# Borders between phases worked token group by token group, in a two-layer recurrent diffusion step

### What is the reference?

```python
def rmsnorm(x, g):
    y = xf * lax.rsqrt(jnp.mean(xf * xf, axis=-1, keepdims=True) + EPS)
    return (y * g).astype(x.dtype)

def conv_ffn(xn, w_in, conv_w, conv_b, w_out, rows):
    a, v = _split(xn @ w_in, (D_FF, D_FF))
    a = dwconv_grid(a, conv_w, rows)          # context tokens: dwconv_seq(a, conv_w[1])
    h = jax.nn.gelu(a + conv_b) * v
    return h @ w_out

def trunk_layer(x, mod, l, p, init, rows):
    shift1, scale1, gate1, shift2, scale2, gate2 = jnp.split(mod[:, None, :], 6, axis=-1)
    xn = rmsnorm(x, p['norm_mix_pre'][l]) * (1.0 + scale1) + shift1
    y, new = even_mixer(...) if l % 2 == 0 else odd_mixer(...)      # each ends in ... @ w_out
    x = x + gate1 * rmsnorm(y, p['norm_mix_post'][l])
    xn = rmsnorm(x, p['norm_ffn_pre'][l]) * (1.0 + scale2) + shift2
    y = conv_ffn(xn, ...)
    x = x + gate2 * rmsnorm(y, p['norm_ffn_post'][l])
    return x, new
```

### What was edited?

There are four weight slots, so that four blocks are at hand. The last four blocks of an output projection, and the first four of the phase behind a border, are worked token group by token group; the small matmuls of the norms stand between their matmuls. Sums of squares come from squares on ScalarE, added up over the tiles by GpSimd (norm of the product) or VectorE (norm of the residual sum), and from three 128x1 matmuls. The feed-forward order is a, v, down of the pair before, a, v; in the last pair a, a, v, v, down, down, with tiles of its own for the last `hh` and `hl`. GpSimd clears the pads and `y`. The gate logits of the odd layer stand in the border ahead of it, and the loop over its heads is unrolled. Memory is laid out anew for that.

```diff
+SLOTS = 4
+        hl_last = sb("hl_last", [128, 2, T], f32r, scope=ffn_scope)
+        hh_last = sb("hh_last", [128, 2, T], f32r, scope=ffn_scope)
+        TOTAL, POST, PRE = 2, 3, 1
+        POSTS, PRES = (0, 1, 3), (2, 4, 5)
 # GpSimd
+            def add_square(g, last):
+                q = done["units"] % 2
+                done["units"] += 1
+                pool.wait_ge(sq_full, made.next(sq_full))
+                link(nc.gpsimd.tensor_tensor(ssq[:, tg(g)], ssq[:, tg(g)], sq[q], ALU.add), sq_free)
+                if last:
+                    nc.gpsimd.memset(tickp[:, :], 0.0).then_inc(group_summed, 1)
+            def ffn_sums(followed):
+                for g in range(3):
+                    for i in range(KT):
+                        pool.wait_ge(sq_full, made.next(sq_full))
+                        if i:
+                            link(nc.gpsimd.tensor_tensor(xt[:, 0, tg(g)], xt[:, 0, tg(g)], xt[:, i, tg(g)], ALU.add))
+                    nc.gpsimd.memset(tickp[:, :], 0.0).then_inc(group_summed, 1)
...
 # TensorE
+            def over_features(norm, squares):
+                pe.wait_ge(std_ready, n.before(std_ready))
+                n.next(std_ready)
+                for c in range(3):
+                    last = mm(mb[TOTAL][:, 4 * norm + c:4 * norm + c + 1], squares[:, c * CH:(c + 1) * CH], ones[:, 0:1])
+                last.then_inc(gram_full, 1)
+            def boundary_out(columns):
+                norm_banks_free()
+                project_heads(slot())
+                for _ in range(3):
+                    project_all(slot())
+                by_groups({(1, 0): {4: sum_post(0, ssq)}, (1, 1): {0: scale(0)},
+                           (2, 0): {2: sum_pre(0), 5: scale(2), 7: sum_post(1, ssq)}, (2, 1): {2: scale(1)}}, False)
+                head = {(0, 0): {4: sum_post(2, ssq)}, (0, 1): {0: scale(3), 5: sum_pre(1)}, (0, 2): {0: scale(4)},
+                        (1, 1): {7: sum_pre(2)}, (1, 2): {3: scale(5)}}
+                for j, at in enumerate(columns):
+                    head.setdefault(at, {})[KT] = lambda j=j: ada(j)
+                by_groups(head, True)
+            def boundary_odd():
...
+                down_last(True)
+                by_groups({(0, 1): {5: sum_pre(1)}, (0, 2): {0: scale(4)}, (1, 1): {7: sum_pre(2)}, (1, 2): {3: scale(5)},
+                           (2, 1): {KT: lambda: logits(0)}, (2, 2): {KT: lambda: logits(1)}}, True)
             def ffn(layer):
-                for j in range(1, 4):
+                def pair():
+                    block(0)
+                    block(1)
+                    down()
+                    block(2)
+                    block(3)
+                with n.loop(pe, f"pe.ffn{layer}", 4):
+                    pair()
+                    pair()
+                pair()
+                for j in range(4):
+                    block(j)
+                down()
 # ScalarE
+            def half_squares(g, half):
+                act.wait_ge(x_half, n.next(x_half))
+                four = slice(4 * half, 4 * half + 4)
+                fn(xt[:, four, tg(g)], y[:, four, tg(g)], ACT.Square).then_inc(half_squared, 1)
+            def boundary_out(layer, x_source, stores):
...
+                for b in range(4):
+                    head(2, b)
+                gelu(0)
+                upper(0)
+                gelu(1)
+                upper(1)
...
-            boundary(project_out(), a["x"], 0, 1)
-            boundary(ffn(0), x_saved_dram, 1, 0)
+            load_heads()
+            boundary_out(0, a["x"], 256)
+            ffn(0)
+            boundary_odd()
 # VectorE
+            def tree(g):
+                dve.wait_ge(half_squared, n.next(half_squared, 2))
+                for w in (4, 2, 1):
+                    link(v.tensor_tensor(xt[:, 0:w, tg(g)], xt[:, 0:w, tg(g)], xt[:, w:2 * w, tg(g)], ALU.add),
+                         tree_ready if w == 1 else dve_order)
+            def last_groups():
+                tree(1)
+                post_scale(2)
+                pre_norm(1)
+                post_add(2, 0)
+                lower(1, 0)
+                lower(1, 1)
+                post_add(2, 1)
+                lower(1, 2)
+                lower(1, 3)
+                tree(2)
+                pre_norm(2)
+                for q in range(4):
+                    lower(2, q)
...
 # order of the feed-forward blocks
-    for p in range(FP):
-        blocks.append(a_(2 * p))
+    for p in range(FP - 1):
+        blocks += [a_(2 * p), v_(2 * p)]
         if p:
             blocks += down(p - 1)
-        blocks += [v_(2 * p), a_(2 * p + 1), v_(2 * p + 1)]
-    return blocks + down(FP - 1)
+        blocks += [a_(2 * p + 1), v_(2 * p + 1)]
+    p = FP - 1
+    return blocks + [a_(2 * p), a_(2 * p + 1), v_(2 * p), v_(2 * p + 1)] + down(p - 1) + down(p)
```

More of the change, by code:

```diff
@@ L71 @@
                'ss_ready': 1,
[L72 to L100, removed]
+               'w_used0': 1,
+               'w_used1': 1,
+               'w_used2': 1,
+               'w_used3': 1},
  'act.ret': {'act_order': 6,
@@ L286 @@
               'pj_free2': 4,
[L287 to L305, removed]
+              'w_ready0': 1,
+              'w_ready1': 1,
+              'w_ready2': 1,
+              'w_ready3': 1},
  'pe.ret': {'ada_loaded': 64,
@@ L531, in build @@
         sb("under_vt", [128, NC * DVG], scope=odd)
+        sb("to_cc", [128, 72], scope=odd)
+        oq = sb("oq", [128, T], scope=odd)
+        ok = sb("ok", [128, T], scope=odd)
+        ov = sb("ov", [128, 2, T], scope=odd)
+        w2 = ada_w[0:48, 0:4 * DK]
+        w2s = ada_w[0:48, 4 * DK:5 * DK]
+        la = [ov[:, d, :] for d in range(2)]
+        la_first = [og[:, :, :].rearrange("p c n -> p (c n)")[:, d * T:(d + 1) * T] for d in range(2)]
         odd.close()
@@ L702, in _, with splits @@
-            split(0)
-            split(1)
-            with made.loop(pool, "pool.split", NBLK // 2 - 1):
-                for s in range(2):
-                    split(s)
+                nc.gpsimd.tensor_tensor(wl[s][:, :], raw[r][:, :], wh[s][:, :].bitcast(f32), ALU.subtract).then_inc(w_ready[s], 1)
+            def splits(turns):
+                first = done["blocks"]
+                with made.loop(pool, "pool.split", turns):
+                    for i in range(SLOTS):
+                        split(first + i)
+                done["blocks"] += SLOTS * turns
@@ new lines, in ffn_sums @@
+            def ffn_sums(followed):
+                for g in range(3):
+                    for i in range(KT):
[3 more added lines that the diff above has]
+                    nc.gpsimd.memset(tickp[:, :], 0.0).then_inc(group_summed, 1)
+                if followed:
+                    split()
+                    split()
@@ L711, in _ @@
+            for n in range(SLOTS):
+                split()
+            splits(8)
+            split()
+            out_sums(256, 6)
+            splits(16)
+            ffn_sums(True)
+            splits(6)
+            split()
+            out_sums(384, 12)
+            splits(15)
+            split()
+            split()
+            ffn_sums(False)
+            assert done["blocks"] == NBLK, done
         @block.tensor
@@ L774, in project_all, with unit, by_groups @@
                     project(s, c)
+            def unit(s, g, u, between, fresh):
+                c = u % 3
+                if g == 0:
+                    pe.wait_ge(w_ready[s], n.next(w_ready[s]))
+                pe.wait_ge(pj_free[c], n.before(pj_free[c]))
+                n.next(pj_free[c])
+                at = slice(g * TG, (g + 1) * TG)
+                for k in range(KT):
+                    if k in between:
+                        between[k]()
+                    if fresh and k % 2 == 0:
+                        pe.wait_ge(xl_ready, n.next(xl_ready))
+                    w = slice(k * 128, (k + 1) * 128)
+                    last = exact(pj[c][:, 0:TG], wh[s][:, w], wl[s][:, w], xh[:, k, at], xl[:, k, at], k == 0, k == KT - 1)
+                last.then_inc(w_used[s] if g == 2 else pj_full[c], 1)
+                if KT in between:
+                    between[KT]()
+            def by_groups(between, fresh):
+                slots = [slot() for _ in range(4)]
+                for u in range(12):
+                    g, b = u // 4, u % 4
+                    unit(slots[b], g, u, between.get((g, b), {}), fresh and b == 0)
             def claim(i):
@@ new lines, in over_features, with over_tokens @@
+            def over_features(norm, squares):
+                pe.wait_ge(std_ready, n.before(std_ready))
+                n.next(std_ready)
+                for c in range(3):
+                    last = mm(mb[TOTAL][:, 4 * norm + c:4 * norm + c + 1], squares[:, c * CH:(c + 1) * CH], ones[:, 0:1])
+                last.then_inc(gram_full, 1)
+            def over_tokens(norm):
+                i = POST if norm in POSTS else PRE
+                pe.wait_ge(rstd_ready, n.next(rstd_ready))
```

(255 more changed lines are left out.)

945 lines of the change are left out of this document (460 added, 485 removed), and 17 rows, old and new, of the table PER.

### Where does the old version spend its time?

One profiled execution on the slowest core, in us unless ns is written; L12 is line 12 of the kernel. 1 busy time (PEld: TensorE's weight loads), 2 busy tenths in 40 slices (PEclk: granted clock), 3 DMA queues, 4 the chain that ended last, 5 costly groups with the idle time before them and its releaser, 6 DMA issues. The chain is left out here.

```text
span 3732.7 us, 49419 instructions
## 1 busy us (share of the span) xinstructions
PE 3382.5 (91%) x19579; PEld 3292.2 (88%) x19579; DVE 1904.4 (51%) x2395; ACT 793.5 (21%) x1513; POOL 990.9 (27%) x435
## 2 busy tenths in 40 slices
PE   8799998987989999999987988888698999999995
PEld 8788888986989999999987877777697999999995
DVE  1333332222275666566566233434337776777775
ACT  1433332112141111111112332333214111111110
POOL 1112111112223333333330211111122434434430
PEclk8899999988999999999998988989899999999997
DMA  4111111122312111111222001101231111111112
GB/s 164 41 47 55 57 57 57 54 70 94 107 69 71 59 56 56 67 67 59 75 85 79 33 26 39 41 25 41 81 113 41 40 45 39 39 45 39 40 38 102
DMA packets 86089, 225.58 MB, mean 60 GB/s; under 512 B 8000, under 2 KB 45120, under 8 KB 85872
## 3 DMA queue, kind: packets, MB, share of 16 engines
q1 hardware_dynamic: 44064, 163.16, 12.5%
q10 hardware_dynamic: 41936, 61.17, 4.7%
HBM read 193.89 MB, written 30.41 MB: 60 GB/s over the span
## 5 line engine op out<-in xcount | busy, mean ns | idle before, releaser
L717 PE MATMUL bank<-xh,wh 128*128 128x384 f32 x3888 | 1356.5, 349 | 83.0 <-DVE xl L2098 35.1
L717 PE MATMUL bank<-xl,wh 128*128 128x384 f32 x3888 | 1330.3, 342 | 0.0
L717 PE MATMUL bank<-xh,wl 128*128 128x384 f32 x3888 | 1328.3, 342 | 0.0
L698 POOL TENSOR_TENSOR wh<-raw,ones 128x1024 fp32r<-128x1024 f32 x206 | 421.5, 2046 | 2637.2 <-PE bank L717 1600.3
L717 PEld LDWEIGHTS bank<-xh,wh 128*128 128x128 f32 x3888 | 756.3, 195 | 112.3 <-issue 79.4
L717 PEld LDWEIGHTS bank<-xl,wh 128*128 128x128 f32 x3888 | 756.0, 194 | 0.5
L717 PEld LDWEIGHTS bank<-xh,wl 128*128 128x128 f32 x3888 | 753.2, 194 | 0.0
L2119 DVE SCALAR_TENSOR_TENSOR cc<-pad,cw,cc 128x1024 f32<-128x1024 f32 x352 | 633.1, 1798 | 7.6
L700 POOL TENSOR_TENSOR wl<-raw,wh 128x1024 fp32r<-128x1024 f32 x206 | 564.3, 2739 | 16.2
L717 PE MATMUL bank<-hh,wh 128*128 128x384 f32 x1056 | 364.6, 345 | 42.7 <-DVE hl L2129 27.8
L717 PE MATMUL bank<-hl,wh 128*128 128x384 f32 x1056 | 360.6, 342 | 0.0
(11 more groups left out here) (232 smaller groups left out, 2717.5 us busy)
## 6 DMA issues: line engine op xcount, KB each, us to landing
raw<-in_w SPq DMA_DIRECT2D x206, 512.0 KB, 3.3
ada_w<-in_ada SPq DMA_DIRECT2D x80, 512.0 KB, 3.4
residual_scratch<-y ACTq DMA_DIRECT2D x9, 1536.0 KB, 5.6
xg<-residual_scratch ACTq DMA_DIRECT2D x9, 1536.0 KB, 7.8
xr<-mixer_scratch ACTq DMA_DIRECT2D x16, 576.0 KB, 3.8
front<-in_ada SPq DMA_DIRECT2D x16, 512.0 KB, 7.3
y<-in_x SPq DMA_DIRECT2D x1, 4608.0 KB, 19.1
mixer_scratch<-hout ACTq DMA_DIRECT2D x24, 192.0 KB, 1.9
```

What stands on the lines that cost most here:

```text
L698: nc.gpsimd.tensor_tensor(wh[s][:, :], raw[s][:, :], ones[:, 0:1].broadcast_to([128, 1024]), ALU.mult).then_inc(w_hi[s], 1)
L717: return nc.tensor.matmul(out, lhsT, rhs, start=start, stop=stop)
```

### What were the times without the change?

| | us |
|---|---|
| median of 3 runs (lowest to highest) | 3732.8 (3732.07 to 3733.01) |
| the profiled execution: its own time | 3734.57 |
| the profiled execution: span in the trace | 3732.7 |
| PE busy | 3382.5 (91%) |
| PEld busy | 3292.2 (88%) |
| DVE busy | 1904.4 (51%) |
| ACT busy | 793.5 (21%) |
| POOL busy | 990.9 (27%) |
| granted clock, mean (share of full speed) | 0.938 |

### What happened to the run time?

Change in run time: -1.4%.

| | before | after |
|---|---|---|
| median us (lowest to highest) | 3732.44 (3727.42 to 3733.01), 4 runs | 3678.59 (3672.85 to 3681.99), 4 runs |
| ratio after/before, 95% interval | | 0.9856 (0.9841 to 0.9872) |
| span of the profiled execution | 3732.7 | 3678.7 |
| granted clock, mean | 0.938 | 0.929 |
| PE / DVE / ACT / POOL busy | 3382.5 / 1904.4 / 793.5 / 990.9 | 3299.5 / 1970.9 / 863.4 / 1106.8 |

The change saves 1.44%, 54 us. Forecast were 178 us less, and the time lies outside the range.

A forecast was written before the change was run, and what follows sets the result against it. TensorE was taken as the pace, not kept fed at the three borders and the end: 3733 us less 216 us removed, plus about 40 us of new waits, stalls and lost clock, gives 3555 us, range 3510 to 3605.

The forecast's parts named there:

- the fall of the waits: Borders and end: TensorE's waits for rstd, xl and hl were to shrink or go, beside the removed gram matmuls.
- Gram matmuls, 125 us: Borders and end, 21 of 24 token groups: 125 us of TensorE work becomes three tiny matmuls a norm.
- The waits to go: Borders and end: about 45 us for rstd, about 22 us for xl; two waits for hl, 12.8 us each.
- New waiting for the norms, 7 us a border: Each border: VectorE has about 20 us of work a group, so some 7 us of waiting for xl or rstd.
- The long waits for hl ahead of the last down blocks: Last pair of the feed-forward: two waits of 12.8 us each go with the new block order.
- The end: Behind 3652.92 us: 80 us for 144 down matmuls that are 25 us; a tail of about 25 us left.
- The gate logits under the odd border, 12 us: Odd layer: its gate logits now run under the border, saving about 12 us.
- More stall at the start of each feed-forward, 15 us: ScalarE finishes both gelus before emptying the third projection block, behind 18 taps of up to 1.8 us: about 15 us, twice.
- Clock: Beside the new stalls some clock lost remains; no size of its own, within the 35 to 50 us coming back.
- The feed-forward without gain: Inside the feed-forward TensorE runs nearly without a gap, so no gain there beyond the last pair.

### Why was the prediction wrong?

**The main cause.** The prediction took 125 us of gram matmuls off TensorE's time, took some 93 us of its waits off beside them, and let 35 to 50 us of new waits and lost clock come back. The step that failed is the fall of the waits. From the last four blocks of a projection to the end of its feed-forward, in both layers together, 120.6 us of gram matmuls went, but TensorE's idle time did not fall by 40 to 50 us, as this sum has it: it rose from 131.3 to 154.8 us. Two terms that the prediction gave no time of their own came beside it. The 128x1 matmuls of the new sums take 16.9 us, and the same 10440 weight matmuls take 24.4 us longer, at a lower mean clock. With 2 us more in the mixer heads, the 121 us of removed work leave the 54 us measured.

**Why the waits did not go.** Removed work and removed waits were added up, and they are not independent. In the old order a border ran at the pace of a chain through VectorE, ScalarE and a few small matmuls, and the gram matmuls mostly filled time in which TensorE would have waited. With seven eighths of the border grams left out of the old kernel 99.8 us of matmuls went, the wait for rstd (one over the root mean square) grew from 54.1 to 108.4 us, and the time fell by only 25 us (ratio 0.9934). In the new order TensorE has token groups to work on under the chain, and the gram work counts for more: put back into the new kernel, ahead of the new small matmuls, it cost 88 us, and the time was 1.0092 of that before the change. But the waits on the norm chain are still there under other names. At the borders and the end they were 68 us before (51.7 for rstd, 16.2 for xl, the lower half of the shifted norm) and are 74 us after (22.1 for rstd, 30.6 for xl, 21.0 for the summed squares). What the order is worth by itself, with gram matmuls in place of squares, was not run.

**What came new.** Behind each border into a feed-forward TensorE waits for VectorE. The four projection blocks ahead of the feed-forward, with what stands among them, win 45.5 and 46.9 us, and its first seven blocks lose 34.6 and 45.1. Some of this is norm work that moved behind the line between the two stages, but 21.2 and 29.1 us are lost in the last three of the seven. Worked group by group, the first four blocks come out together, so the first convolution starts late, and both convolutions stand between it and the first down block. In layer 1 they lie between 2808 and 2855 us, and TensorE has two blocks of about 12.5 us each left besides the last of the four. It waited 27.7 us at a stretch. VectorE took about as long for the two convolutions before (51.9 us from the first tap to the second hl, the lower half of the hidden tile, against 52.9 us after), but then TensorE had about four blocks under them. With six of nine taps left out of the first two convolutions this wait fell to 9.5 us and the kernel took 24 us less.

**Point by point.**

- Gram matmuls, 125 us: the size was right (120.6 us in the trace before, 125.2 us of busy time when put back), and they are gone. What they free depends on the order, 25 us in the old one and 75 to 90 us in the new one.
- The waits to go were misread a little: those for rstd at the borders and the end are 51.7 us and not 45, those for xl 16.2 us and not 22, and of the long waits for hl one is 12.8 us and the other 9.7. The terms as listed add up to about 230 us and not 216.
- New waiting for the norms, 7 us a border: too little. The 68 us there before became 74 us, where the forecast left about 21. The odd border alone has 16.2 us at a stretch for one rstd that VectorE computes last and TensorE asks for first. A kernel with that order mended was not run.
- The long waits for hl ahead of the last down blocks: gone, as forecast. The end was to shrink from 80 us, counted from the first of the last two down blocks, to about 50 us; it took 67 us. 29 us of that lie behind the last down matmul, near the forecast of 25.
- The gate logits under the odd border, 12 us: not told apart. That stage won 30.3 us in all.
- More stall at the start of each feed-forward, 15 us: the place and the convolution were named, ScalarE's order was given too much weight, and the size was too small: one wait of 27.7 us in layer 1 and one of 14.9 us in layer 0. The 1.8 us taken as the most that a tap costs is the mean of all taps; beside GpSimd's splits the taps took 2.81 and 3.31 us. Emptying the fifth and sixth block earlier changed nothing (ratio 0.9874 against 0.9856): the wait of 27.7 us became 9.8 us for the pads, 6.8 us for hl and 4.9 us for y. GpSimd's splits of the refilled weight slots beside the first convolution count for 13.1 us in layer 1 and 5.2 us in layer 0 of these blocks. With both taken away 12.2 us of waiting stay in layer 1.
- Clock: it was named, but the two stalls of 15 us and the three waits of 7 us already fill the 35 to 50 us. The mean granted clock went from 0.938 to 0.929, and the weight matmuls lost 24.4 us. In the long wait of layer 1 the granted clock was 0.50 from 2838 to 2861 us.
- The feed-forward without gain: right for layer 1 (2.6 us less). In layer 0 it loses 11.2 us: three stops of 1.5 us at turns of the loop, 2.1 us for conditioning matmuls that stood elsewhere before, and 4.4 us in the weight matmuls, with a stretch at the lower clock behind a stop. The loop body now holds two pairs of tiles. With one pair a turn, in the kernel before, there was no such stop, and in layer 1, where the two pairs come without conditioning matmuls, none was over 0.7 us. What causes them stays open.

### What carries over to other kernels?

Work taken off the busiest engine saves time only where that engine sets the pace, and its waits did not go with the work here: it still waited 74 us for the norms, against 68 us before. First take the work out alone, or shorten it to a stub, and see whether its time turns into a wait. A phase worked group by group fills the border ahead of it, but it delivers its first whole result late: count what the next engine must do between that result and the moment it is needed, and what the first engine has to do meanwhile. Place the refills of prefetched weights by what else uses the splitting engine's path then, not only by when a slot comes free.

### What did the hardware show?

A convolution tap on VectorE (three operands, two of them tensors in SBUF) took 1.30 us with GpSimd idle, and 2.81 to 3.31 us beside GpSimd's splits, which slowed too, from 1.89 and 2.4 us to 2.88 and 3.26 us. Eight taps took 10.53 us with the splits left out and 23.1 us beside them. This agrees with the Trainium skill, "SBUF — State Buffer", section "Who interferes with whom": a VectorE instruction with two SBUF inputs contends with a GpSimd instruction that reads SBUF.

Filler can keep the clock up. With most of the gram matmuls left out of the old order the mean granted clock fell from 0.938 to 0.928, and with them put back into the new order it rose from 0.929 to 0.937. At the lower of the two levels (1.2 and 2.4 GHz) the 384-column matmuls followed each other at 0.32 us, at the higher at 0.17 us. The Trainium skill, "TensorE: Matmul & The Clock Gate", section "What's actually happening", says that the gate follows how busy the engine has been; the two runs agree.
